# A tanh at the gates' eviction, two weight blocks loaded into dead token columns, and more first products ahead of the last sums

### What does this kernel compute?

```
def _merge(x, oa, za, ob, zb, ga, gb, gate, w_br_a, w_br_b, w_out):
    ya = (oa * jax.nn.silu(za)) @ w_br_a
    yb = (ob * jax.nn.silu(zb)) @ w_br_b
    h = jax.nn.sigmoid(ga) * ya + jax.nn.sigmoid(gb) * yb
    return x + gate * (h @ w_out)
...
p = h_norm @ w_in          # qa ka va za  qb kb vb zb  ga gb
oa = neighbourhood attention (8 heads), ob = windowed attention with sinks (8 heads)
```

### Which lines change?

Gates are stored in DRAM already passed through functions: units of ga and gb as tanh of half the value, units of za and zb as (tanh + 1) times the value, which takes one more DVE instruction per unit (24 units, all in the first three turns of kind A). The factors of one half move into the scale `sc`. The silu and sigmoid activations of the last stage go away, and its products become (g + 1) times the first product in one DVE instruction. The four pieces `oz0` are gated in steps 3, 4, 5 and 7 of the last turn (before: 5, 6, 7 and 8). Weight blocks 2 and 3 are loaded by SyncE in steps 6 and 7 into token columns that no later unit reads (before: by ACT's queue after the last scores), and the first `gt` loads go to step 4. Four more first products have an earlier place on PE: `branch(0, 1)` stands before the second-last sums, and `branch(2, 0)` and `branch(2, 1)` before the last sums.

```
+            def times_linear(u):
+                n = UNITS[pb][u][2]
+                before = UNIT0[pb] + u
+                slot = gst[:, GATE_SLOT[before], 0:n]
+                dve.wait_ge(tanh_done, silus(before + 1))
+                dve.scalar_tensor_tensor(out=slot, in0=slot, scalar=1.0, in1=d_ps[:, before % 2, 0:n],
+                                         op0=ALU.add, op1=ALU.mult).then_inc(g_done, 1)
...
-                act.activation(gst[:, slot, 0:n], d_ps[:, before % 2, 0:n], ACT.Copy).then_inc(g_done, 1)
+                act.activation(gst[:, slot, 0:n], d_ps[:, before % 2, 0:n], ACT.Tanh, scale=0.5
+                               ).then_inc(tanh_done if is_silu(pb, u) else g_done, 1)
...
                 gate(s + UNITS_AHEAD)
+                if A:
+                    tile_highs(s)
                 gate_out(s + UNITS_AHEAD)
-                tile_highs(s)
-                if last and s == 4:
-                    for n in range(PIECES):
-                        first_silu(act, f, n)
+                if not A:
+                    tile_highs(s)
...
             for s in range(STEPS):
+                if A and s > 0 and is_silu(pb, s - 1):
+                    times_linear(s - 1)
                 if s > 0:
                     minima(s)
...
-                if last and s >= 5:
-                    first_gated(dve, f, s - 5)
+                if last and s in GATED_AT:          # [3, 4, 5, 7]
+                    first_gated(dve, f, GATED_AT.index(s))
...
+                if last and s == 4:
+                    (waits for the gate stores)
+                    load_gt(sp, f, io, 0, 0)
+                    load_gt(sp, f, io, 0, 1)
                 if last and s == 6:
                     sp.wait_ge(o_out, p * 32 + 16)
                     load_first_sums(sp, f, io, 3)
+                    sp.wait_ge(d_done, UNIT0[pb] + 7)
+                    load_weight(sp, f, io, 2)
                 if last and s == 7:
-                    (waits, load_gt 0 and 1)
+                    load_weight(sp, f, io, 3)
...
             if last:
-                act.wait_ge(s_done, (pb + 1) * STEPS)
-                load_weight(act, f, io, 2)
-                load_weight(act, f, io, 3)
                 return
...
 def weight_raw(f, m):
+    if m < 4:
+        return f["unused"][:, 4 * (m - 2):4 * (m - 1), 0:256]
     return f["stage"][(m - 2) % 4]
...
+        sp.wait_ge(s_done, ALL * STEPS)
+        load_w(4)
+        sp.wait_ge(m_done, ALL * 2 * STEPS)
+        load_gate(0, 2)
+        load_w(5)
         sp.wait_ge(w_lo, TILES_TOTAL)
-        load_w(4)
+        load_w(6)
         for slot in range(2):
             sp.wait_ge(g_out[slot], in_slot(slot, UNIT0[ALL]) * 16)
-        load_w(5)
         sp.wait_ge(pv_done, ALL * STEPS)
-        load_gate(0, 2)
         load_gate(0, 3)
-        load_w(6)
...
                     branch(0, 0)
                     branch(1, 0)
+                    branch(0, 1)
                     weighted(pe, PAIRS - 1, STEPS - 2)
-                    branch(0, 1)
                     branch(1, 1)
+                    branch(2, 0)
+                    branch(2, 1)
                     weighted(pe, PAIRS - 1, STEPS - 1)
...
-                dve.tensor_tensor(tp[j % 2][:, br, :], b_ps[:, j % 2, br, 0:CT], gt[(j + 2) % GSLOTS][:, br, :], ALU.mult
-                                  ).then_inc(b_prod, 1)
+                dve.scalar_tensor_tensor(out=tp[j % 2][:, br, :], in0=g[:, br, :], scalar=1.0, in1=b_ps[:, j % 2, br, 0:CT],
+                                         op0=ALU.add, op1=ALU.mult).then_inc(b_prod, 1)
```

More of the change, by code:

```diff
@@ L79, with is_silu, silus @@
 NT = 7
+SILU_BLOCKS = 8
+def is_silu(p, u):
+    return p * GPP + UNITS[p][u][0] < SILU_BLOCKS
+def silus(units):
+    every = [is_silu(p, u) for p in range(2 * PAIRS) for u in range(len(UNITS[p]))]
+    return sum(every[:units])
 GATE_SLOT = [(UNIT0[p] + u) % 2 if p < PAIRS else u % 2 for p in range(2 * PAIRS) for u in range(len(UNITS[p]))]
@@ L899, in pairs @@
     PROMPT_READY = 4 if A else 1
+    GATED_AT = [3, 4, 5, 7]
     def tile(i, part, k):
@@ L916, in pairs @@
         comb_in = [sem("comb_in0"), sem("comb_in1")]
+        tanh_done = sem("tanh_done")
         ko_done, ko_out, q2_zero = (sem(n) for n in ("ko_done", "ko_out", "q2_zero"))
@@ L919, in pairs @@
     else:
+        tanh_done = None
         const_in, m3_done, esk_done = (sem(n) for n in ("const_in", "m3_done", "esk_done"))
@@ L1205, in body @@
                     load_gt(sp, f, io, 0, 1)
+                if last and s == 6:
+                    sp.wait_ge(o_out, p * 32 + 16)
+                    load_first_sums(sp, f, io, 3)
+                    sp.wait_ge(d_done, UNIT0[pb] + 7)
+                    load_weight(sp, f, io, 2)
+                if last and s == 7:
+                    load_weight(sp, f, io, 3)
             if A and p == PAIRS - 1:
@@ L1576, in scale_factors @@
                 dve.wait_ge(scale, 4)
-                dve.tensor_scalar(sc[:, :], g_ps[:, P:P + 1], 1e-20, 1.0 / UP / UP, ALU.max, ALU.mult).then_inc(scale, 1)
+                dve.tensor_scalar(sc[:, :], g_ps[:, P:P + 1], 1e-20, 0.25 / UP / UP, ALU.max, ALU.mult).then_inc(scale, 1)
                 dve.tensor_scalar(gs[:, :], g_ps[:, P:P + 1], 1e-20, 1.0 / UP, ALU.max, ALU.mult).then_inc(scale, 1)
@@ L1797, in body @@
                 add_halves(dve, p, STEPS - 3)
+            if A and is_silu(pb, STEPS - 1):
+                times_linear(STEPS - 1)
             if ahead:
@@ L1815, in weight @@
 def weight(f, m, part):
-    return f["wb"][m][:, part, :] if m < KD else f["wo"][m - KD][:, part, :]
+    w = f["wb"][m][:, part, :] if m < KD else f["wo"][m - KD][:, part, :]
+    return w.rearrange("p (k c) -> p k c", c=256) if m < 4 else w
 def weight_raw(f, m):
+    if m < 4:
+        return f["unused"][:, 4 * (m - 2):4 * (m - 1), 0:256]
     return f["stage"][(m - 2) % 4]
@@ L1833, in tile_high_f @@
     act.wait_ge(f["w_in"][(m - 2) % 4], ((m - 2) // 4 + 1) * 16)
+    if m == KD - 1:
+        act.wait_ge(f["w_lo"], 2)
     act.activation(weight(f, m, 0), weight_raw(f, m), ACT.Copy).then_inc(f["w_hi"], 1)
@@ L1846, in load_weight @@
     src = io["w_br"][m] if m < KD else io["w_out"][:, m - KD, :]
+    if m < 4:
+        src = src.rearrange("p (k c) -> p k c", c=256)
     sp.dma_start(weight_raw(f, m), src).then_inc(f["w_in"][(m - 2) % 4], 16)
@@ L1865, in load_gt @@
     sp.dma_start(f["gt"][(j + 2) % GSLOTS][:, :, :], src).then_inc(f["gt_in"][j % GSLOTS], 16)
-def first_silu(act, f, n):
-    act.wait_ge(f["first_in"][n], 16 if n == 3 else 32)
-    act.activation(f["oz0"][:, n, 0, :, :], f["oz0"][:, n, 0, :, :], ACT.Silu).then_inc(f["silu_done"], 1)
 def first_gated(dve, f, n):
     oz0, og = f["oz0"], f["og"]
-    dve.wait_ge(f["silu_done"], n + 1)
     dve.wait_ge(f["first_in"][n], 32)
@@ L1905, in finish_tables @@
     f["gt_in"] = [sem(f"gt_in{s}") for s in range(GSLOTS)]
-    for n in ("w_hi", "w_lo", "silu_done", "og_prod", "og_hi", "og_lo"):
+    for n in ("w_hi", "w_lo", "og_prod", "og_hi", "og_lo"):
         f[n] = sem(n)
@@ L1926, in finish @@
     w_in = f["w_in"]
-    silu_done, og_prod, og_hi, og_lo = f["silu_done"], f["og_prod"], f["og_hi"], f["og_lo"]
+    og_prod, og_hi, og_lo = f["og_prod"], f["og_hi"], f["og_lo"]
     s_done, m_done, exp_done, c_split, o_done, g_done, pv_done = (
@@ L1932, in finish @@
     gt_in = f["gt_in"]
-    sig_done, b_prod, summed, mg_hi, mg_lo = (sem(n) for n in ("sig", "b_prod", "summed", "mg_hi", "mg_lo"))
+    b_prod, summed, mg_hi, mg_lo = (sem(n) for n in ("b_prod", "summed", "mg_hi", "mg_lo"))
     b_done = [sem("b_done0"), sem("b_done1")]
@@ L1960, in load_w @@
         def load_w(m):
-            if m >= 6:
+            if m >= 8:
                 wait_split(sp, f, m - 4)
+            elif m >= 6:
+                sp.wait_ge(w_in[m - 6], 16)
             load_weight(sp, f, io, m)
@@ L2033, in _ @@
     def _(act):
[L2034 to L2041, removed]
         def root(i, e):
@@ L2049, in root @@
                            ).then_inc(rms_done, 1)
[L2051 to L2054, removed]
         act.wait_ge(d_done, UNIT0[ALL])
         tile_high_f(act, f, 2)
+        low_half(act, PAIRS - 1, STEPS - 3)
+        tile_high_f(act, f, 3)
+        low_half(act, PAIRS - 1, STEPS - 2)
         act.wait_ge(o_done, ALL * STEPS - 1)
         act.dma_start(io["o_d"][ALL - 1, :, 2 * P:LAT - P], ost[:, 2 * P:LAT - P]).then_inc(o_out, 16)
-        tile_high_f(act, f, 3)
         low_half(act, PAIRS - 1, STEPS - 1)
@@ L2064, in body @@
             if not first:
-                sigmoid(i, 0)
-                sigmoid(i, 1)
-            if not first:
                 for e in range(2):
@@ L2070, in body @@
             for j in range(KD):
-                if 0 < j < KD - 1:
-                    sigmoid(i, j + 1)
                 if first:
@@ L2080, in body @@
                     act.dma_start(io["o_d"][ALL - 1, :, LAT - P:TOK], ost[:, LAT - P:TOK]).then_inc(o_out, 16)
```

(36 more changed lines are left out.)

### What does the profiler show before the change?

How to read it: one execution, slowest core, us unless ns; L and a number is a source line. 1 busy time by engine, 2 the same in 40 slices (tenths; PEclk the granted TensorE clock), 3 DMA queues, 4 the chain that set the end, 5 groups by cost and what they waited for, 6 DMA issues and landing times.

```text
span 1129.6 us, 18389 instructions
## 1 busy us (share of the span) xinstructions
PE 1077.5 (95%) x6459; PEld 958.4 (85%) x6459; DVE 774.1 (69%) x1535; ACT 623.5 (55%) x1125; POOL 103.7 (9%) x115
## 2 busy tenths in 40 slices
PE   7999999999999999998999999999998599999997
PEld 1899888989989998887898888888887489898896
DVE  6869668767767876685877877788678465445343
ACT  6842247645744773664676575577577364344342
POOL 0000100000000000000000000000001164343430
PEclk9999999999999999999999999999998899999999
DMA  9824638964893985599398399399298995443630
GB/s 360 315 92 140 196 100 164 186 182 93 175 217 84 175 171 160 122 188 244 85 189 183 62 195 188 110 184 177 77 238 153 200 314 174 147 167 112 204 131 38
DMA packets 319503, 188.99 MB, mean 167 GB/s; under 512 B 256182, under 2 KB 298166, under 8 KB 319420
## 3 DMA queue, kind: packets, MB, share of 16 engines
q1 hardware_dynamic: 305308, 164.92, 60.3%
q10 hardware_dynamic: 14112, 23.01, 6.7%
HBM read 94.27 MB, written 32.78 MB: 112 GB/s over the span
## 4 chain that ended last, share of the span: by engine, by line
PE 70%; DVE 9%; DMA 8%; SPq 5%; ACT 4%; issue 3%; DVEq 0%; ACTq 0%
PE d_ps_pairs L94 19%; PE s_ps_pairs L94 11%; PE y_ps L2166 10%; PE b_ps L94 9%; PE o_ps_pairs L1046 6%; PE v_ps L94 4%; DMA xl<-pl 4%; PE s_ps_pairs L1267 4%; PE s_ps_pairs L1268 4%; SPq L1170 3%; DVE pl L1726 2%; DVE mn L1649 2%; DMA x<-in_w_ada 2%; ACT pr L1410 1%; ACT ph L1430 1%
## 5 line engine op out<-in xcount | busy, mean ns | idle before, releaser
L94 PE MATMUL d_ps_pairs<-h,wt 128*128 128x384 f32 (+4 forms) x1848 | 350.9, 345 | 2.6 <-ACT craw L1448 2.5
L94 PEld LDWEIGHTS d_ps_pairs<-h,wt 128*128 128x128 f32 x1848 | 322.0, 190 | 17.2 <-ACT craw L1448 2.7
L94 PE MATMUL s_ps_pairs<-h,wt 128*128 128x512 f32 (+1 forms) x864 | 172.4, 357 | 1.6 <-DVE q L1609 1.6
L94 PEld LDWEIGHTS s_ps_pairs<-h,wt 128*128 128x128 f32 x864 | 142.3, 190 | 23.8 <-DVE q L1609 1.8
L1410 ACT ACTIVATE pr<-s_ps_pairs,mx 128x896 f32<-128x896 f32 (+1 forms) x128 | 124.7, 977 | 65.4 <-DVE mx L1671 65.1
L1726 DVE SCALAR_TENSOR_TENSOR pl<-pr,rden,ph 128x896 f16<-128x896 f32 (+1 forms) x128 | 141.2, 1124 | 24.1 <-DMA xl<-pl 16.5
L1430 ACT ACTIVATE ph<-pr,rden 128x896 f16<-128x896 f32 (+1 forms) x128 | 124.7, 1011 | 11.2 <-DVE rden L1707 6.6
L2166 PE MATMUL y_ps<-wo,mg 128*128 128x512 f32 (+1 forms) x504 | 113.2, 385 | 0.0
L2166 PEld LDWEIGHTS y_ps<-wo,mg 128*128 128x128 f32 x504 | 91.3, 188 | 20.6
L1649 DVE TENSOR_REDUCE mn<-s_ps_pairs 128x2 f32<-128x1024 f32 x64 | 78.2, 1223 | 34.3 <-PE s_ps_pairs L1268 33.9
L94 PE MATMUL b_ps<-og,wb 128*128 128x256 f32 x720 | 89.5, 286 | 3.3 <-DVE tp L2243 3.3
(11 more groups left out here) (236 smaller groups left out, 1620.8 us busy)
## 6 DMA issues: line engine op xcount, KB each, us to landing
wraw<-in_w_gate SPq DMA_DIRECT2D x24, 512.0 KB, 4.3
gt<-gates_d SPq DMA_DIRECT2D x40, 256.0 KB, 4.3
wada<-in_w_ada SPq DMA_DIRECT2D x12, 512.0 KB, 7.3
gates_d<-craw ACTq DMA_DIRECT2D x30, 192.0 KB, 3.0
oz<-gates_d SPq DMA_DIRECT2D x20, 256.0 KB, 4.5
oz<-o_d SPq DMA_DIRECT2D x20, 256.0 KB, 4.0
x_f<-in_x SPq DMA_DIRECT2D x10, 512.0 KB, 6.6
y<-y_f SPq DMA_DIRECT2D x9, 512.0 KB, 2.7
```

Of the source, the lines that this page charges most:

```text
L94: mm = eng.matmul(out, lhs(a, k), rhs(b, k), start=(k == 0 and i == 0), stop=(k == n_k - 1 and i == 2))
```

### What were the times without the change?

| what | kernel before |
|---|---|
| median of 3 executions | 1130.07 us (1129.25 to 1131.9) |
| the profiled execution, its span | 1131.4 us, 1129.6 us |
| PE busy | 1077.5 us (95%) |
| DVE busy | 774.1 us (69%) |
| ACT busy | 623.5 us (55%) |
| PE's share of the chain that ended last | 70% |
| PE waits for `xl<-pl` (transposes), whole span | 20.6 us in 12 waits, longest 10.3 |
| PE waits for `pr` (exponentials), whole span | 6.1 us in 6 waits, longest 4.4 |
| `oz<-o_d`, 256 KB, median from issue to landing | 4.0 us |
| granted TensorE clock, 870 to 905 us | 0.85 of full speed |

### Did it help?

The kernel now needs 0.57% less time.

The changed kernel takes 1123.05 us (median of 4 executions, 1122.68 to 1123.55) against 1130.09 us before, a ratio of 0.9943 with a 95% interval of 0.9925 to 0.996: 7.0 us less by the medians, 6.4 us by the ratio. Its profiled execution took 1122.68 us, with a span of 1120.9 us.

A forecast was written before the change was run, and what follows sets the result against it. The prediction took PE to bound the kernel, with gains only where PE stands idle, around the last turn. Its terms, 4.4 + 1.5 + 5 + 2 - 4 - 1, gave about 8 us faster: 1122 us, between 1115 and 1129 us.

The forecast's parts named there:

- Silu off ACT: Step 5 of the last turn: silu and its table loads leave ACT, saving 4.4 us of PE wait and 1.5 us of clock.
- the clock's 1.5 us: After PE's 4.36 us wait in the last turn, PE runs at a lower clock for some microseconds; removing this saves 1.5 us.
- The hand-over: Passage from last turn to last stage, where PE waits 10.27 us, then 3.25 us; savings of 5 us and 2 us.
- the 5 us: Saving on PE's 10.27 us wait, from two more first products in it and about 1 MB fewer loads ahead of the transposes.
- PE's first wait: At the hand-over to the last stage, PE's 10.27 us wait for the last turned probabilities; 5 us to be saved.
- The second wait: At the hand-over, PE's 3.25 us wait for a product behind late weight and gate loads; should mostly go, saving 2 us.
- The fourth piece: Step 7 of the last turn: DVE waits about 4.5 us for its load ahead of the last minima; charged 4 us.
- The 24 multiplications on DVE: Additional DVE instructions of about 0.6 us each, expected to hide in DVE's free time; 1 us charged for disturbance.
- the case in which all 14 us of them do (1136 us): Strongest opposing case: the 24 multiplications hold back gate banks or minima, all 14 us reach PE, time 1136 us.
- The later chunks: Silu and sigmoid leave ACT in the later chunks, where PE did not wait for them: no gain.
- the sum of 8 us: Whole kernel: 4.4 + 1.5 + 5 + 2 - 4 - 1, about 8 us faster, 1122 us.

### Why was the prediction right?

**The main cause.** The kernel became 7.0 us faster because two of PE's waits in the last turn went away: the one for exponentials that ACT delayed by silu and two table loads, and the one for the last turned probabilities, whose transposes had been issued right behind 1.5 MB of loads, 1 MB of that on ACT's queue. With silu alone put back the kernel took 4.7 us more than changed; with the hand-over to the last stage alone put back (the places of these loads and of three first products) 5.1 us more; with both put back 9.5 us more, each known to about 3 us (ratio to before 1.0027, interval 1.0012 to 1.0042). The gain is what remains of 9.5 us after about 3 us of costs.

**Silu off ACT: forecast 5.9 us (4.4 for the wait, 1.5 for the clock), measured 4.7 us, known to about 3.** The wait of 4.36 us at the scores of step 6 went away, and with four silu activations put back it came back at 4.39 us. Of the clock's 1.5 us the profiled execution shows at most 0.7: PE's busy time in the last steps of the last turn fell from 29.40 to 28.70 us for the same 187 matmuls. One step later PE met a new wait of 1.85 us, and behind it the granted clock was 0.50 of full speed from 858 to 861 us (the lower of its two levels, 1.2 of 2.4 GHz), so that a matmul of 512 columns took 0.63 us again where 0.40 us is usual. That drop need not belong to the change: in the six other profiled kernels that leave silu out, PE waited 1.04 to 1.81 us at the same scores, and the clock stayed at 1.00 from 855 to 864 us. The new wait does belong to it. ACT stood 3.55 us ahead of `ph`, the high halves of the probabilities, until the transposes of the step before had landed (6.4 to 7.2 us after issue); in the kernel before, ACT was busy with the late exponentials at that time.

Tanh on every gate unit does not bring other table loads among the exponentials. Groups of instructions on ACT, changed kernel, all the table loads of the span:

```profile
L2072 ACT ACT_TABLE_LOAD x3 | 3.8, 1283 | 0.1
L2074 ACT ACT_TABLE_LOAD x3 | 3.8, 1283 | 0.1
...
L605 ACT ACT_TABLE_LOAD x1 | 1.3, 1283 | 0.7 <-PEq L2506 0.7
L607 ACT ACT_TABLE_LOAD x1 | 1.3, 1283 | 0.0
L1420 ACT ACT_TABLE_LOAD x1 | 1.3, 1283 | 0.0
```

None stands at the gate line, where 77 activations took 489 ns in the mean, against 491 ns for the plain copies before. The Trainium skill, page "ScalarE: Activation LUTs", section "Table sets: the hidden batching unit", puts exp and tanh in one set; the trace agrees, with 77 tanh activations among the exponentials and no table load at their line. The span has 9 table loads where there were 23, since silu and sigmoid are gone.

**The hand-over: forecast 7 us (5 and 2), measured 5.1 us, known to about 3.** For the 5 us the prediction let about 1 MB of loads leave the queue ahead of the last transposes and put two more first products into PE's first wait. The wait of 10.27 us ended because the last transposes landed in a median of 3.1 us after issue instead of 9.4 us, so the loads were the mechanism. The products were not: with PE's order of the products alone put back the transposes still landed in 3.0 us, PE waited 0.30 us for them, and the kernel took 0.9 us more, which is not distinguishable from no change. (Three first products moved, `branch(0, 1)`, `branch(2, 0)` and `branch(2, 1)`, not four.) The early products need the early weights: with the weights alone put back on ACT's queue the kernel took 4.1 us more, as PE then waited 2.84 us for weight block 2 ahead of the last sums.

Which loads, the prediction did not say; 1.5 MB stood shortly before the last transposes, and 0.5 MB still does. The traces point to weight blocks 2 and 3 on ACT's queue, 1 MB: in the five profiled kernels with these there the last transposes landed in medians of 6.5 to 9.4 us, in the five without in 3.0 to 3.2 us. The first two `gt` loads, put back alone on SyncE's own queue, left the landing at 3.0 us and delayed the issue instead, from 5.63 to 8.40 us after PE's first product; the kernel took 0.7 us more. By the times both kinds of load count: with weights and order put back the kernel took about 1 us more, with the `gt` loads put back as well 5.1 us more. So the `gt` loads belong to the 5.1 us, and how these divide stays open.

The second wait, from which 2 us were to come, grew from 3.25 to 4.89 us: the load of weight block 6 took 7.99 us, and the gated products stand behind its split. That term had the wrong sign.

The Trainium skill, page "DMA: Bandwidth & Descriptors", section "Queues, rings and completion order", states that the SyncE and ACT queues have their rings on the same 16 DMA engines, and that each engine takes its queues in turn, packet by packet. Loads on ACT's queue would then take their share from transposes on SyncE's, and the landing times agree with that: 7.3 us with 1 MB on ACT's queue ahead of the transposes, 3.0 us with 1 MB on SyncE's own, of which half had landed by then. No run puts the same amount equally shortly before them on either queue, so the queue and the amount still under way are not separated.

**The fourth piece: forecast a stall of 4.5 us that costs 4, measured a stall of 3.99 us; its cost is about 2.1 us by the ratios, not distinguishable from none or from 4.** The change gates the last of the four pieces one step earlier, before its load has landed. DVE waited 3.99 us for that load and PE then 4.39 us for the last exponentials, as forecast from the issue time and the landing time of the load. With the piece gated a step later, the kernel took 1121.16 us. In the traces PE then reaches the first product 5.25 us earlier and the first second product 2.80 us earlier, counted from the same gate unit. So the size at the place was right, and about half of it is taken up behind it, by three short waits (2.09 us in all) and by the wait for weight block 6, which grew from 4.89 to 6.15 us.

**The 24 multiplications on DVE: forecast 1 us, not resolved.** They took 594 ns each (0.6 us was the estimate). In 140 us of the turns of kind A PE was busy for 138.54 us where it was 139.61, so they did not reach PE as a whole, and the case in which all 14 us of them do (1136 us) did not come. With silu and hand-over put back, the parts that are left cost about 3 us together. About 2.1 us of that fall to the fourth piece, which leaves 1 us for these and all else, within the uncertainty. The trace of that run agrees: against the kernel before it takes 4.47 us more from the gate unit of step 5 to PE's first product (37.71 us), where the fourth piece is, and 2.63 us less from there to the first second product (42.17 us).

**The later chunks: forecast nothing, measured nothing.** From the first second product to the end the kernel took 210.53 us against 210.51 us, with ACT's busy time there halved from 83.05 to 40.08 us.

The places of the two gains and of the stall were right. That the sum of 8 us held as well as it did is in part luck, because the errors went both ways: the gain of 2 us from the second wait did not come there, silu and the hand-over measured smaller than forecast, and so did the cost of the fourth piece. Each of these differences is within the uncertainty of the runs. What stays open is the division within the hand-over. One profiled execution with all of it put back spends 39.13 us from the first product to the first second product, and the kernel before spent 44.80 us. The weight blocks are written to their new place in smaller pieces (ACT's queue moved its 1.18 MB between 876 and 890 us in 1200 packets, in the kernel before in 432), and the new order of the later loads stayed; whether one of these or the scatter between executions makes the difference was not tried.

### What carries over to other kernels?

Price a change at the wait it removes, and then look one step further for the wait that the removed one had hidden: here 4.36 us at PE were worth 4.7 us, but 4.39 us of another wait about 2.1 us (each known to about 3 us; in the traces 2.80 of 5.25 us came through), since a weight load downstream was already the next limit. A transfer that PE waits for belongs ahead of bulk loads, or the bulk loads have to be issued where nothing urgent follows, whichever queue they are on: here loads on the same queue delayed its issue (by 2.77 us), and with loads on the other queue it landed 4.2 us later. Work moved off an engine that nothing waits for (silu and sigmoid in the later chunks) is worth nothing there.

### What did the runs show of the hardware?

A transpose of 768 columns landed in 2.8 to 3.4 us with 512 KB issued on its own queue (SyncE's) in the 5 us before it, in 6.7 to 8.0 us with 1 MB issued on ACT's queue instead, and in 8.3 to 10.4 us with 512 KB on its own and 1 MB on ACT's. The same amounts put back in the changed kernel gave 5.3 to 7.7 us. With 1 MB on its own queue, issued 5.3 to 6.4 us before and half of it landed, it landed in 2.8 to 3.3 us. Where it landed late the issue too was slow: two transposes occupied SyncE's queue for 9.14 us in the kernel before and for 4.00 us with the weights alone on ACT's queue, instead of 2.73 us, and held back the weight loads behind them.

Loads whose effect alone could not be told from none cost more together: 0.7 us (the `gt` loads) and about 1 us (weights with the old order) alone, 5.1 us together. The uncertainty of about 3 us on each does not exclude that they simply add.

Executions of one kernel scatter, in these runs by different amounts: 1122.68 to 1123.55 us in four executions of the changed one, 1119.87 to 1126.65 us in ten with only PE's order put back, 1126.13 to 1133.07 us in 27 of the kernel before; four are few to judge by. The profiles show stretches ahead of the last turn that are alike in program and differ: the gate unit of step 5 began at 842.00 us in the changed kernel and at 845.85 us with the order back. So stretches between two events of one trace were compared here, and times only by ratios.
